# Level scores of the recurrent heads: only the query columns of second halves are moved, and the result is packed in the bank

**Profile.** One profiled execution on the slowest core, in us unless ns is written; L12 is line 12 of the kernel. 1 busy time (PEld: TensorE's weight loads), 2 busy tenths in 40 slices (PEclk: granted clock), 3 DMA queues, 4 the chain that ended last, 5 costly groups with the idle time before them and its releaser, 6 DMA issues.

```text
span 1640.5 us, 24813 instructions
## 1 busy us (share of the span) xinstructions
PE 1573.2 (96%) x8735; PEld 1359.4 (83%) x8735; DVE 1272.0 (78%) x1528; ACT 1086.3 (66%) x1395; POOL 71.0 (4%) x51
## 2 busy tenths in 40 slices
PE   7999899999999889999999999999999999999995
PEld 6888789999888777887888888888888888888884
DVE  4488655554457648998998998998998998998995
ACT  4366544443447537877877887887887787887884
POOL 0005100000003400000000000000000000000000
PEclk9999999999999989999999999999999999999998
DMA  7331235355424088998998998998998998998960
GB/s 255 137 140 67 79 128 191 117 198 188 153 104 155 1 317 301 380 375 308 365 376 314 375 375 307 370 377 311 371 370 316 362 381 312 363 390 305 376 228 29
DMA packets 188684, 433.43 MB, mean 264 GB/s; under 512 B 6327, under 2 KB 8580, under 8 KB 188612
## 3 DMA queue, kind: packets, MB, share of 16 engines
q1 hardware_dynamic: 187472, 429.48, 71.7%
q0 software_dynamic: 672, 2.59, 0.5%
q10 hardware_dynamic: 468, 0.40, 0.1%
HBM read 430.58 MB, written 1.87 MB: 264 GB/s over the span
## 4 chain that ended last, share of the span: by engine, by line
PE 91%; DVE 4%; ACT 2%; issue 2%; DMA 0%; DVEq 0%; POOL 0%; SPq 0%; ACTq 0%
PE bank L706 80%; PE bank L994 2%; PE bank L1025 1%; PE bank L1075 1%; PE bank L803 1%; DVE w_lo L445 1%; PE bank L680 1%; PE bank L831 1%; PE bank L695 0%; DVE tiles L1592 0%; PE bank L970 0%; PE bank L778 0%; PE bank L895 0%; PE bank L677 0%; ACT tiles L1228 0%
## 5 line engine op out<-in xcount | busy, mean ns | idle before, releaser
L1757 DVE TENSOR_TENSOR w_lo<-ring,w_hi 128x1024 fp32r<-128x1024 f32 x675 | 810.5, 1223 | 87.1 <-ACT w_hi L1380 59.1
L1380 ACT CAST w_hi<-ring 128x1024 fp32r<-128x1024 f32 x675 | 709.1, 1056 | 172.6 <-PE bank L706 171.8
L706 PE MATMUL bank<-w_hi,xg_hi 128*128 128x512 f32 x896 | 357.2, 399 | 1.6 <-DVE xg_lo L1790 1.6
L706 PE MATMUL bank<-w_lo,xg_hi 128*128 128x512 f32 x896 | 349.6, 390 | 0.0
L706 PE MATMUL bank<-w_hi,xg_lo 128*128 128x512 f32 x896 | 348.7, 389 | 0.0
L445 DVE TENSOR_TENSOR w_lo<-ring,w_hi 128x1024 fp32r<-128x1024 f32 x138 | 175.4, 1273 | 146.2 <-ACT w_hi L438 146.1
L706 PE MATMUL bank<-x_hi,w_hi 128*128 128x272 f32 x864 | 258.6, 299 | 11.8 <-DVE x_lo L1480 5.8
L706 PE MATMUL bank<-x_hi,w_lo 128*128 128x272 f32 x864 | 253.4, 293 | 0.0
L706 PE MATMUL bank<-x_lo,w_hi 128*128 128x272 f32 x864 | 253.0, 293 | 0.0
L706 PEld LDWEIGHTS bank<-w_hi,xg_hi 128*128 128x128 f32 x896 | 168.3, 188 | 36.3 <-issue 3.4
L706 PEld LDWEIGHTS bank<-w_lo,xg_hi 128*128 128x128 f32 x896 | 168.1, 188 | 36.0
(11 more groups left out here) (247 smaller groups left out, 1431.0 us busy)
## 6 DMA issues: line engine op xcount, KB each, us to landing
ring<-in_moe_w_dram SPq DMA_DIRECT2D x338, 1024.0 KB, 6.7
ring<-in_w_in_dram SPq DMA_DIRECT2D x14, 2048.0 KB, 7.8
ring<-in_dense_w_dram SPq DMA_DIRECT2D x14, 2048.0 KB, 7.7
ring<-in_w_out_dram SPq DMA_DIRECT2D x4, 2048.0 KB, 9.0
ring<-in_dense_w_dram SPq DMA_DIRECT2D x2, 1536.0 KB, 6.9
ring<-in_dense_w_dram SPq DMA_DIRECT2D x2, 1024.0 KB, 5.2
tiles<-in_x_dram SPq DMA_DIRECT2D x2, 512.0 KB, 4.6
out_dram<-u_tok SPq DMA_DIRECT2D x2, 512.0 KB, 3.6
```

The source lines that it names most:

```text
L706: i = pe.matmul(out, *((w, x) if w_first else (x, w)), start=start and k == 0 and p == 0, stop=stop and k == len(pairs) - 1 and p == 2)
L1380: act.copy(WH[:, (len(UNITS) + m) % NW, :], src).then_inc(hi_ready, 1)
L1757: dve.tensor_tensor(WL[:, i, :], src, WH[:, i, :].bitcast(F32), ALU.subtract).then_inc(lo_ready, 1)
```

**Starting point.**

- median of three runs: 1642.09 us
- lowest and highest: 1640.43, 1642.39 us
- profiled execution: its own time, and its span: 1642.32 us, 1640.5 us
- TensorE busy: 1573.2 us (96%)
- VectorE busy: 1272.0 us (78%)
- ScalarE busy: 1086.3 us (66%)
- GpSimd busy: 71.0 us (4%)

**Computes.**

```python
    bc = jnp.cumsum(lc, axis=-2)                       # log decay, summed
    def step(S, inp):
        qi, ki, vi, bi = inp
        inter = jnp.einsum('bhtk,bhkv->bhtv', qi * jnp.exp(bi), S)
        rel = bi[..., :, None, :] - bi[..., None, :, :]
        decay = jnp.exp(jnp.where(causal[:, :, None], rel, -jnp.inf))
        scores = jnp.einsum('bhtk,bhsk,bhtsk->bhts', qi, ki, decay)
        intra = jnp.einsum('bhts,bhsv->bhtv', scores, vi)
```

**Change tried.** For levels v > 0 TensorE moves only the query columns of second halves: half of the segment's columns, picked out of the tile with a stride. The result is written without gaps, so four heads fill half of a bank (a quarter each of 64 columns for a segment of 128 tokens), and VectorE reads it from there with the layout that fits. The weights, the number of matmuls, the waits, level 0 and the elements that VectorE copies are as before.

```diff
+        def second_halves_packed(x, v):
+
+            return x if v == 0 else x.rearrange("p (n m) -> p n m", m=LEVELS[v])
+
...
                         for h in range(HEADS):
-                            out = banks[LEVEL_BANKS[n % 4]][0:tn, h * P:h * P + tn]
                             k, q = ((K, Q) if v == 0 else (X[v % 2], X[v % 2]))
-                            ins = pe.matmul(out, k[:, h, t0:t0 + tn], q[:, h, t0:t0 + tn], start=True, stop=True)
+                            w = tn if v == 0 else tn // 2
+                            out = second_halves_packed(banks[LEVEL_BANKS[n % 4]][0:tn, h * w:(h + 1) * w], v)
+                            ins = pe.matmul(out, k[:, h, t0:t0 + tn], second_halves(q[:, h, t0:t0 + tn], v),
+                                            start=True, stop=True)
                         ins.then_inc(lv_full, 1)
...
-                        bank = banks[LEVEL_BANKS[n % 4]][0:tn, :].rearrange("p (h t) -> p h t", h=HEADS)[:, :, 0:tn]
+                        bank = banks[LEVEL_BANKS[n % 4]][0:tn, 0:HEADS * (tn if v == 0 else tn // 2)]
                         m = second_halves(masks[0:tn, v, 0:tn], v).unsqueeze(1)
                         out = ST[g][0:tn, :, :]
-                        if v > 0:
-                            out, bank = (x.rearrange("p h (n two m) -> p h n two m", two=2, m=LEVELS[v])[:, :, :, 1, :]
-                                         for x in (out, bank))
+                        if v == 0:
+                            bank = bank.rearrange("p (h t) -> p h t", h=HEADS)
+                        else:
+                            out = out.rearrange("p h (n two m) -> p h n two m", two=2, m=LEVELS[v])[:, :, :, 1, :]
+                            bank = bank.rearrange("p (h n m) -> p h n m", h=HEADS, m=LEVELS[v])
                         dve.copy_predicated(out, m.to_broadcast(list(out.shape)), bank).then_inc(lv_drained, 1)
```

**Forecast.** The prediction took TensorE alternating with VectorE and ScalarE as the path, with weight loads setting the matmul pace. 1642.1 us less 1.0 us for shorter records and last matmuls, nothing for VectorE, gave 1641.1 us, range 1638.0 to 1644.0.

**Effect.** Change in run time: +0.32%.

The changed kernel takes 1645.87 us (median of 13 executions, 1644.82 to 1649.27), the kernel before in the same comparison 1641.16 us (13 executions, 1639.86 to 1642.91). The ratio is 1.0032 with a 95% interval of 1.0023 to 1.0040: slower by 4.7 us.

A forecast was written before the change was run, and what follows sets the result against it.

The forecast's parts named there:

- the weight loads set the pace: TensorE's matmul records in levels above 0: the 128x128 float32 weight load, not the moving columns, limits them after the change.
- each record shrinks by 8 ns, 0.13 us a level: Matmul records of levels above 0: from 112 ns towards 104 ns each, 1.8 us over about 14 levels if all counted.
- The 104 ns: Estimated shortest record at full clock, read from the router's logits at about 207 ns and a granted clock of 0.50.
- The 207 ns: Time per record of the router's logits: 32 records, 8 moving columns each, in 6.83 us less the tail.
- The forecast gain of 1.0 us: Levels above 0: about half of 1.8 us on the path, plus a few short last matmuls, removed.
- VectorE's copies stay as they are: VectorE's copies of the levels: same elements as before, so no gain was given.
- the clock would hold in layer 0: Layer 0's output matmuls: clock stays at 1.00; if it fell, 4.6 us would double; slower by over 0.2%: 0.10.
- its price, 1646 us: Kernel time if lighter columns let layer 0's clock fall and its outputs' 4.6 us double.
- the chance of 0.10: Chance given to the whole kernel being slower by over 0.2%; a clock fall was the strongest way there.

**Why the prediction was wrong.**

The prediction was 1641.1 us (1638.0 to 1644.0), no measurable change; the kernel took 1645.87 us. **The main cause is TensorE's clock.** With 64 instead of 128 moving columns in levels 3 to 7, the granted clock falls to 0.50 in these levels: in layer 0, where it had stayed at 1.00, and some 10 us earlier than before in layer 1. In the profiled executions that costs 4.23 us in layer 0 (from level 0 to the output projection) and 3.29 us in layer 1 (from level 0 to the mean squares behind the outputs) on the chain of waits, and 3.0 us came back in the stretches behind. A kernel with the same strided reads and a packed result, but which moved each second half twice, so 128 columns, took 1641.18 us with the clock back at 1.00 in layer 0. The mean clock of a whole execution was 0.974 to 0.977 in all 13 of the changed kernel, and 0.982 to 0.985 in all with 128 columns for which it is on record.

**That the weight loads set the pace: right.** The prediction read from the router's logits, 8 moving columns a record, that columns would not be the limit. A level and the product behind it take 4.82 us at full clock with 128 columns (1.78 + 3.04) and with 64 (1.73 + 3.09). That it is the weights' columns that count is seen in the segment of 16 tokens, with 16 weight columns and 16 moving ones: its records start 25 ns apart (158.87 to 159.02 us in the kernel before), those with 128 weight columns 112 ns, even with 8 moving columns. The Trainium skill, page "TensorE: Matmul & The Clock Gate", section "LDWEIGHTS (loading the stationary operand)", puts a weight load at its columns / 1.2 ns; for 128 columns that is an estimate of 107 ns. The trace agrees closely at full clock: 1.78 us for 16 records is 111 ns each. At a granted clock of 0.50 it has 213 ns, twice the estimate, and the measurement decides.

**That each record shrinks by 8 ns, 0.13 us a level: mis-sized, it measured 0.** The 104 ns came from halving a pace at the low clock, 207 ns for 8 columns, and setting it against 112 ns at full clock. The 207 ns is the whole piece over its 32 records; the starts of these records lie 213 ns apart, but for the first two, which lie 70 ns apart. At that clock 64 columns in the changed kernel go at 213 ns too (31 records with starts from 165.6 to 172.0 us, so 6.4 / 30), and outputs of 128 columns take 0.43 us for two. And the pace at full clock is a little more than half of 213 ns: in the changed kernel part of the router's logits ran at full clock, and there 18 records of 8 columns start from 607.8 to 609.7 us, 112 ns apart, as with 128 columns. A level of 64 columns ends 0.05 us sooner where its end is waited for, and not at all in a stream. The forecast gain of 1.0 us was therefore near nothing: the gap to the measured time is in the main not a gain missed but a cost that had been given a small chance.

**That VectorE's copies stay as they are: right.** For the levels above 0 they are 256 elements a partition before and after. On the chain the last ones take 0.44 to 0.46 us each in both kernels.

**That the clock would hold in layer 0, with one chance in ten of a fall: the step that failed.** The mechanism was named and its price, 1646 us, came within 0.2 us of the median, but that is in part luck: it priced 4.6 us for the outputs of layer 0 alone. Measured in the profiles are 3.14 us more in those outputs (7.99 for 4.85 us), 1.1 us more in the levels ahead of them, and 3.29 us in layer 1, for which it had no term, as its outputs ran at 0.54 already; against that stand the 3.0 us that came back. In layer 1 the levels are what changed: from level 3 to the last copy they took 13.35 us before and 16.96 us after. No row stood behind the chance of 0.10: a clock of 1.00 in one layer's outputs and 0.54 in the other's does not tell how near it is to falling in the levels. What the runs showed is that the records stay as long while each moves half the columns, and that this is enough: the clock fell in every profiled kernel with 64 columns in levels 3 to 7, in both layers.

**Packing and strides.** With the columns halved but written to their old places the kernel took 1646.24 us, so the packed layout is neither the cost nor a cure.

**What the clock followed.** With 112 columns in levels 3 to 7 and 64 in levels 1 and 2, the records last as long as with 64 and the schedule is the same, but the clock holds through these levels in layer 0, is low for only some 3 us of them in layer 1 (with 64 columns, for 16 us), and the median is 1640.54 us. With 128 columns in levels 1 and 2 and 64 in levels 3 to 7 it falls and the time is 1647.38 us. So it is the columns moved in the late levels, not the length of the records, the waits or the early levels. Not settled is why the clock was low for longer in two of the twelve executions with 112 columns (1647.3 us, mean clock 0.977), and why the low patches move from one profile to the next.

**What to carry to other kernels.**

Before cutting moving columns of a float32 matmul, look at what sets the pace of its records: here they stayed at 111 or 112 ns with 128, 112 and 64 columns at full clock, so the cut bought nothing in a stream. Then look at the granted clock in the stage and just behind it; columns taken from inside records that stay as long can cost more than they save, and here the price was records of nearly twice the length, for some 17 us in layer 0 and some 20 us in layer 1. (In layer 1 the clock of the kernel before already dipped; in layer 0 it did not, so a stage without a dip is not safe.) A cheap test of such a suspicion is to move the same columns twice: it restores the number of columns moved and undoes little else of the change.

**What the runs showed of the hardware.**

- TensorE recorded as busy did not keep its clock. It fell at 162 to 163 us, shortly behind 4 us of full busy time in levels 3 and 4 (157 to 161 us), and stayed at 0.50 from 552 to 560 us with TensorE busy for all of it, on records of 64 columns.
- In layer 1 it came back to 1.00 in the outputs that follow, 128 columns a record and back to back, some 4 us after their start (568.30 to about 572 us). On back-to-back records of 112 columns it fell at about 549.8 us and was back by about 553.2 us.
- Float32 records with 128x128 weights go at the same pace with 8, 64, 112 and 128 moving columns, at either clock: 111 to 112 ns at 1.00 and 213 ns at 0.50. With 16 weight columns and 16 moving ones they start 25 ns apart at 1.00.
- A strided read of moving columns, down to single elements two apart (level 1), goes at the same pace as a whole row: 112 ns a record in both. So does a strided result in the bank: level 1 written to columns two apart takes 1.73 us, as when packed. Moved twice, level 1 takes 1.82 us where it takes 1.78 us whole, some 2% more.
